# Token-wise norm sums, one joint norm for two, pooled groups in descending order, and a part of the gate rows on ScalarE

**Profile.** One profiled execution on the slowest core, in us unless ns is written; L12 is line 12 of the kernel. 1 busy time (PEld: TensorE's weight loads), 2 busy tenths in 40 slices (PEclk: granted clock), 3 DMA queues, 4 the chain that ended last, 5 costly groups with the idle time before them and its releaser, 6 DMA issues.

```text
span 2450.4 us, 38168 instructions
## 1 busy us (share of the span) xinstructions
PE 2337.9 (95%) x13568; PEld 1301.9 (53%) x13568; DVE 1705.9 (70%) x2984; ACT 1053.0 (43%) x1496; POOL 602.6 (25%) x490
## 2 busy tenths in 40 slices
PE   7999889999999998999999999988999989999998
PEld 3446765555555566655555555563454444443454
DVE  5326665668899989987988888868353448776235
ACT  4265333666666665544333333344422223332233
POOL 0000461476678641123322222104000010000001
PEclk9999899999999999999999999999999999999998
DMA  5200002487789768889999999913233222222221
GB/s 178 78 26 1 1 20 85 161 285 285 290 297 334 248 218 333 332 316 360 383 359 361 362 362 362 371 55 105 85 112 103 100 90 92 97 102 95 103 86 52
DMA packets 164871, 470.79 MB, mean 192 GB/s; under 512 B 17616, under 2 KB 70736, under 8 KB 163984
## 3 DMA queue, kind: packets, MB, share of 16 engines
q1 hardware_dynamic: 109312, 289.59, 34.1%
q0 software_dynamic: 36864, 134.23, 14.7%
q10 hardware_dynamic: 18576, 45.36, 4.9%
HBM read 421.67 MB, written 47.45 MB: 191 GB/s over the span
## 4 chain that ended last, share of the span: by engine, by line
PE 78%; DVE 12%; issue 4%; POOL 3%; ACT 2%; DMA 1%; DVEq 1%; SPq 0%; POOLq 0%; ACTq 0%
PE psum L536 24%; PE psum L537 23%; PE psum L538 23%; DVE arena L2046 3%; POOL arena L680 2%; PE psum L426 1%; DVE arena L510 1%; DVE arena L2084 1%; DVE arena L2081 1%; DVE arena L2085 1%; DMA arena<-in_urows,arena 1%; PE psum L886 1%; PE psum L860 1%; DVEq L1971 1%; DVE arena L2082 0%
## 5 line engine op out<-in xcount | busy, mean ns | idle before, releaser
L536 PE MATMUL psum<-arena 128*128 128x384 f16 (+2 forms) x3648 | 1261.4, 347 | 36.4 <-DVE arena L467 13.2
L537 PE MATMUL psum<-arena 128*128 128x384 f16 (+2 forms) x3648 | 1264.4, 347 | 0.0
L538 PE MATMUL psum<-arena 128*128 128x384 f16 (+2 forms) x3648 | 1257.8, 346 | 0.0
L536 PEld LDWEIGHTS psum<-arena 128*128 128x128 f16 x3648 | 354.0, 97 | 368.5 <-issue 50.7
L538 PEld LDWEIGHTS psum<-arena 128*128 128x128 f16 x3648 | 353.8, 97 | 324.0 <-issue 8.2
L537 PEld LDWEIGHTS psum<-arena 128*128 128x128 f16 x3648 | 353.6, 97 | 312.0 <-issue 8.3
L510 DVE SCALAR_TENSOR_TENSOR arena<-arena 128x1024 f16<-128x1024 f32 x216 | 268.1, 1244 | 296.5 <-ACT arena L497 296.0
L497 ACT ACTIVATE arena<-arena 128x1024 f16<-128x1024 f32 x216 | 226.1, 1050 | 255.9 <-PE psum L538 243.8
L1635 ACT ACTIVATE arena<-arena 128x1024 f16<-128x1024 f32 x128 | 135.3, 1057 | 297.6 <-PE psum L538 279.6
L516 POOL TENSOR_TENSOR arena<-arena 128x1024 f16<-128x1024 f32 x104 | 214.0, 2058 | 108.3 <-ACT arena L505 107.2
L2352 POOL DMA_INDIRECT arena<-in_v,arena x128 | 133.6, 1044 | 354.8 <-DVE arena L2057 322.5
(11 more groups left out here) (252 smaller groups left out, 2223.4 us busy)
## 6 DMA issues: line engine op xcount, KB each, us to landing
arena<-in_w SPq DMA_DIRECT2D x320, 512.0 KB, 3.5
arena<-in_v SPq DMA_DIRECT2D x128, 512.0 KB, 6.1
early_activations<-arena ACTq DMA_DIRECT2D x124, 192.0 KB, 4.7
arena<-early_activations SPq DMA_DIRECT2D x124, 192.0 KB, 6.0
gate_matrix<-arena ACTq DMA_DIRECT2D x5, 4096.0 KB, 15.9
arena<-gate_matrix SPq DMA_DIRECT2D x32, 640.0 KB, 8.0
arena<-in_xT SPq DMA_DIRECT2D x4, 512.0 KB, 6.8
arena<-in_urows,arena POOLq DMA_INDIRECT x128, 6.7
```

Of the source, the lines that this page charges most:

```text
L536: nc.tensor.matmul(ps, a_h, b_h, start=first, stop=False)
L537: nc.tensor.matmul(ps, a_h, b_l, start=False, stop=False)
L538: return nc.tensor.matmul(ps, a_l, b_h, start=False, stop=last)
```

**Starting point.**

| what | value |
|---|---|
| time, median of 3 (lowest, highest) | 2453.91 us (2451.82, 2454.67) |
| the profiled execution's own time, its span | 2452.19 us, 2450.4 us |
| TensorE busy | 2337.9 us, 95% |
| VectorE, ScalarE, GpSimd busy | 70%, 43%, 25% |
| 0 to 36 us (first norm): TensorE busy | 21.77 us |
| 880 to 1078 us (gate stage): TensorE, VectorE, ScalarE busy | 178.19, 186.11, 101.09 us |
| 1078 to 1605 us (expert output): TensorE busy | 526.37 of 527 us |
| 1605 to 1645 us (two norms): TensorE busy | 33.29 of 40 us |
| 1645 to 1700 us (pooling): TensorE, VectorE busy | 46.54, 49.18 of 55 us |

**Computes.**

```python
x = first_block(...)     # rmsnorm ln1, attention and linear attention, w_out;
                         # rmsnorm ln2, h += peer_ffn(hn): 16384 experts = 128 slabs x 128 rows,
                         # 8 heads pick 16 each; at its end: return rmsnorm(h, final_norm_w)
h = rmsnorm_2(x, mix_norm)                     # the second block begins with another norm
z = h @ w_in                                   # pool, u and v, gates
y_a = pool_mixer(z_pool) @ w_branch_a          # 4 groups, running means over 2, 4, 8, 16 tokens
y_b = u * mixed(rmsnorm_2(v)) @ w_branch_b     # spatial gating, u and v after gelu
x = x + (g_a * y_a + g_b * y_b) @ w_out
x = x + conv_ffn(rmsnorm_2(x, ffn_norm))
x = x + sigmoid(rmsnorm_2(x, ple_norm) @ w_ple_gate) * (p @ w_ple)
return rmsnorm_2(x, final_norm)
```

**Change tried.** Norm sums become token-wise: the squares are the stationary operand and a narrow selector of 4 to 9 columns moves, so that sum, root and reciprocal are held as tokens on partitions x 4 (or 5) columns, and the spread broadcasts such a column. In the first norm VectorE adds five of the eight squared chunks first. The norms `final1` and `mixn` become one: one set of squares with two weightings, both inverse roots from it; six of the eight sums stand in the last expert slab, and the scaling of X for `final1` moves into the pooling stage. The pooled chunks go in descending order, and the first half of the gating values is computed between the pooling projection and the pooled product. Half of one of the four one-hot products of an octet is made by ScalarE, one token at a time.

```diff
@@ Norm.sum
-                    for t in range(TT):
-                        last = nc.tensor.matmul(bank(self.b, P), strip[:, 96 - 32 * t:96 - 32 * t + P],
-                                                self.sq[:, c, t * P:(t + 1) * P], start=first and t == 0,
-                                                stop=c == KC - 1 and t == TT - 1)
+                for t in (0, *range(TT, self.tiles), *range(1, TT)):
+                    rows = P if t < TT else M
+                    w = wpick[:, c, 6 - 2 * t:14 - 2 * t] if self.double else pick[:, TT - t:TT - t + self.n]
+                    last = nc.tensor.matmul(bank(self.sums, self.n)[0:rows], self.squares[:, c, t * P:t * P + rows], w,
+                                            start=first and t == 0, stop=end and t == TT - 1)
@@ Norm.spread
+                for at, b in ((TT, self.b), (0, self.b - 1)) if self.double else ((0, self.b),):
+                    for t in range(self.tiles):
+                        rows = P if t < TT else M
+                        last = nc.tensor.matmul(psum[:, b * 512 + t * P:b * 512 + t * P + rows],
+                                                self.inv[0:rows, at + t:at + t + 1].to_broadcast([rows, P]),
+                                                ident[0:rows, 0:rows], start=True, stop=True)
+                    last.then_inc(spread_done, 1)
@@ Norm.dve
+                if self.double:
+                    dve.wait_ge(ss_done, self.i + 1)
+                    s1, s2 = (bank(self.sums, self.n)[:, j:self.n:2] for j in range(2))
+                    dchain.link(nc.vector.tensor_scalar(moments[:, 0:TT], s1, EPS, None, ALU.add))
+                    dchain.link(nc.vector.scalar_tensor_tensor(out=moments[:, TT:2 * TT], in0=moments[:, 0:TT], scalar=EPS,
+                                                               in1=s2, op0=ALU.mult, op1=ALU.add))
+                    nc.vector.reciprocal(self.std, moments).then_inc(std_done, 1)
@@ TensorE, last expert slab and behind it
                     if last:
                         nc.tensor.transpose(bank(c, P, ND), own_sum[0][:, cols], ident).then_inc(own_turned, 1)
+                        if c >= 2:
+                            n4.sum(pe, c - 2)
...
-            n3 = Norm("final1", 0)
-            for c in range(KC):
-                n3.sum(pe, c)
-            n3.spread(pe)
-
-            n4 = Norm("mixn", 7)
-            for c in range(KC):
+            for c in (KC - 2, KC - 1):
                 n4.sum(pe, c)
             n4.spread(pe)
...
+            pe.wait_ge(final1_out, KC)
+            gating_values(N_SV)
+            pe.wait_ge(zpool_out, KC)
+            for n in range(N_WP, N_SV2):
...
+            pe.wait_ge(v_out, TT)
+            gating_values(N_SV2)
@@ ScalarE, gate stage
+            def low_half(e):
+
+                b = e % 2
+                act.wait_ge(hot_slab_out, e + 1)
+                wait(act, g_done, e * 2 - 2)
+                for j in range(OCT // 2, OCT):
+                    tok = e * OCT + j
+                    last = nc.scalar.activation(hot_low[b][:, j // QUAD, :, j % QUAD],
+                                                hot_slab[b][:, j // QUAD, :, j % QUAD], ACT.Copy,
+                                                scale=idxT[:, 2, tok:tok + 1])
+                last.then_inc(low_out, 1)
...
                     cuts.upto(N_U + e + (i + i // 4 + (i % 4 == 3)) // 2 + 3)
+                    if t * OCT + i + 1 < GT * OCT:
+                        low_half(t * OCT + i + 1)
                     for half in range(2):
                         act.wait_ge(g_done, t * (2 * OCT) + (2 * i + half + 1))
@@ ScalarE, behind the pooling projection
+            gating_values_out(N_SV, 0)
+            for n in range(N_WP, N_SV2):
                 cuts.upto(n + 3)
@@ VectorE
+            n1 = Norm("ln1", 6)
+            n1.add_squares(dve, nc.vector)
...
-                nc.vector.tensor_tensor(hot_low[b], hot_slab[b], col(gatel), ALU.mult).then_inc(hot_out, 1)
+                half = OCT // QUAD // 2
+                nc.vector.tensor_tensor(hot_low[b][:, 0:half], hot_slab[b][:, 0:half], col(gatel)[:, 0:half],
+                                        ALU.mult).then_inc(hot_out, 1)
...
+                if n == N_POOL:
+                    dve.wait_ge(spread_done, n4.i + 2)
+                    for cc in range(KC):
+                        nc.vector.scalar_tensor_tensor(out=X[:, cc, 0:T], in0=X[:, cc, 0:T], scalar=f1[:, cc:cc + 1],
+                                                       in1=bank(n4.b - 1), op0=ALU.mult,
+                                                       op1=ALU.mult).then_inc(final1_out, 1)
```

More of the change, by code:

```diff
@@ L49 @@
 N_POOL = N_U + NK
-N_WP = N_POOL + 8
-N_SV = N_WP + 4
-N_SU = N_SV + 8
+N_SV = N_POOL + 8
+N_WP = N_SV + 4
+N_SV2 = N_WP + 4
+N_SU = N_SV2 + 4
 N_GA = N_SU + 8
@@ L158, in build @@
         perm = base.take(P)
-        strip = base.take(P + 96)
+        pick = base.take(TT + 5)
+        wpick = v3(base.take(KC * 14), KC)
+        w12 = base.take(KC)
+        moments = base.take(2 * TT)
         strip8 = base.take(P + 120)
@@ L375, in build, with __init__ @@
         class Norm:
-            def __init__(self, name, b):
+            def __init__(self, name, b, sums=None):
                 self.i = NORMS.index(name)
[L380 to L383, removed]
+                self.b, self.sums = b, b if sums is None else sums
+                self.w, self.meta, self.double = VEC[name], name == "ln1", name == "mixn"
+                self.cut = name != "final2"
                 self.cols = TM if self.meta else T
[L386 to L389, removed]
+                self.tiles = TT + 1 if self.meta else TT
+                self.n = 2 * TT if self.double else self.tiles
+                self.lo, self.hi = ADDED.get(name, (KC, KC))
+                self.before = sum(ADDED[x][1] - ADDED[x][0] for x in NORMS[:self.i] if x in ADDED)
+                self.sq = nsq1 if self.meta else nsq
+                self.squares = xsq if self.double else self.sq
+                self.std = (nstd1 if self.meta else nstd)[:, 0:self.n]
+                self.inv = (ninv1 if self.meta else ninv)[:, 0:self.n]
             def square(self, c):
-                nc.scalar.activation(self.sq[:, c, 0:self.cols], X[:, c, 0:self.cols],
+                nc.scalar.activation(self.squares[:, c, 0:self.cols], X[:, c, 0:self.cols],
                                      ACT.Square).then_inc(sq_act, 1)
@@ L412, in sum @@
                 first = c == 0
-                if self.pooled is not None and c < FIRST:
-                    if c < FIRST - 1:
+                if self.lo <= c <= self.hi:
+                    if c < self.hi:
                         return
-                    pe.wait_ge(squares_added, (self.pooled + 1) * (FIRST - 1))
-                    c, first = 0, True
+                    pe.wait_ge(squares_added, self.before + self.hi - self.lo)
+                    c, first = self.lo, self.lo == 0
                 else:
@@ L429, in sum @@
[L429 to L454, removed]
+                end = c == KC - 1 or c == self.lo and self.hi == KC - 1
@@ new lines, in add_squares, with spread @@
+            def add_squares(self, eng, op):
+                for c in range(self.lo + 1, self.hi + 1):
+                    eng.wait_ge(sq_act, self.i * KC + c + 1)
+                    if c > self.lo + 1:
+                        eng.wait_ge(squares_added, self.before + c - self.lo - 1)
+                    op.tensor_tensor(self.sq[:, self.lo, 0:self.cols], self.sq[:, self.lo, 0:self.cols],
+                                     self.sq[:, c, 0:self.cols], ALU.add).then_inc(squares_added, 1)
+            def spread(self, pe):
+                pe.wait_ge(inv_done, self.i + 1)
+                for at, b in ((TT, self.b), (0, self.b - 1)) if self.double else ((0, self.b),):
[5 more added lines that the diff above has]
+                    last.then_inc(spread_done, 1)
@@ L775, in _ @@
             pe.wait_ge(lam_step, 1)
-            nc.tensor.matmul(bank(2, 2), ones[0:DH, :], LAMP[0:DH, :], start=True, stop=True).then_inc(lam_step, 1)
-            pe.wait_ge(consts_in, 208)
-            pe.wait_ge(std_done, 1)
+            nc.tensor.matmul(bank(2, 2), pick[0:DH, TT:TT + 1].to_broadcast([DH, P]), LAMP[0:DH, :], start=True,
+                             stop=True).then_inc(lam_step, 1)
+            n1.spread(pe)
             def rope_swap(n):
+                if n == 0:
+                    pe.wait_ge(consts_in, 192)
                 pe.wait_ge(rope_in, n + 1)
@@ L1141, in _ @@
                 spilled(e)
+            n4 = Norm("mixn", 7, sums=0)
             def expert_output(n, s, first=False, last=False):
@@ L1184, in _, with gating_values @@
                     chunk(pe, n, slot(n), bank(n % 4))
[L1185 to L1200, removed]
+            def gating_values(lo):
                 for g in range(4):
-                    n = N_SV + 4 * half + g
+                    n = lo + g
```

(53 more changed lines are left out.)

159 lines of the change are left out of this document (84 added, 75 removed).

**Estimate beforehand.** TensorE was taken as busy for 95% of the span, so only its waits could be won; 11 + 12 + 4 + 4 + 5 = 36 us gave 2418 us, expected between 2406 and 2430.

**Effect.** Change in run time: -0.31%.

The changed kernel takes 2444.44 us (median of 19 runs, 2434.94 to 2453.52), the kernel before 2452.14 us (median of 19, 2446.95 to 2456.15). The ratio is 0.9969, with a 95% interval from 0.9956 to 0.9982: 7.7 us or 0.3% faster, where 36 us were forecast. The mean granted clock of TensorE went from 0.983 to 0.980.

What follows compares the result with a forecast made beforehand.

Steps and rivals of the forecast that it cites:

- The four other norms win 4 us: Norms other than first and joint: 0.8 us each on the reciprocal and a little on the root, 4 us together.
- Count 11 us: Gate stage: VectorE loses about 14 us of product work; 11 us counted, as ScalarE's cuts and evictions queue behind a wait.
- the rival that they stand in series with the products: Gate stage: ScalarE's four small activations in series with each octet add 58 us, kernel about 2473 us; chance of slower 0.03.
- One norm for two between the experts and the second block, forecast 12 us: Between experts and second block: one of two rounds of squares, sums, root, reciprocal and spread goes, 12 us won.
- moving them into the last slab alone brings little: Joint norm: sums moved into the last slab still take TensorE's time, so the move alone brings little.
- The pooled groups in descending order with gating values put in between, forecast 5 us: Pooling: new order hides the 7.7 us wait, Gelus just ahead of pooled outputs return 2 to 3 us; 5 us won.
- The first norm, forecast 4 us: First norm: 3.45 us reciprocal shrinks, VectorE takes over some sums, against a spread of 1 to 2 us; 4 us won.

**Why the forecast was wrong.**

The forecast was 2418 us, with 2406 to 2430 as its range; measured were 2444.44 us, 7.7 us faster than before instead of 36. The direction held, the size did not. The main cause is that two costs which the forecast didn't have ate most of what the change won. By the traces the joint norm and the new order won 18.0 us, about as forecast, the gate stage of the experts 4 us and not 11, and the first norm up to 4. Against that, buffers that had moved in memory took back 10 to 14 us, and the sums of one norm, the one ahead of the last block's gate product, another 6. The changed kernel with 7 unused words in its memory plan and with 128 instead of 4 columns moving in the sums of that norm takes 2428.5 us, 23.7 us less than the kernel before on the same chip; with neither, the change wins 7.7.

**Put at nothing: the addresses.** The forecast priced instructions and waits and took the new small tables as free. They are 137 words where the table that they replace had 224, so all behind them moved by 87 words, 348 bytes. In the changed kernel GpSimd's cuts of 128x1024 then take 2199 ns instead of 2058 and ScalarE's evictions of the gate rows 720 instead of 617. It is shown from both sides: with 7 unused words, which bring every buffer back to its place within 64 bytes, the changed kernel took 2434.0 us, 18.2 us less than the kernel before beside it, and the durations were 2059 and 602 ns; with one unused word the kernel before took 14.4 us more, with 2206 and 733 ns. Of the eleven kernels profiled, the eight with an odd shift (by 1, 9, 137 or -87 words) show the slow cuts (2196 to 2220 ns), and the three with a shift of nothing or of a multiple of 64 bytes the fast ones (2056 to 2059). All four odd shifts are one word more than a multiple of 16 bytes, and no shift by two words or by 16 bytes was tried, so that the odd number itself is what matters, and not the place within 16 bytes, isn't shown. The address costs the change 10 us by the differences to the kernel before and 14 by the ratios (0.9969 and 0.9912), the larger of the two costs. With the joint norm and the new order alone the kernel was 10.2 us faster, though its two stretches won 17.5: it too had its buffers moved, by 137 words.

The cost is seen best in the query heads, where GpSimd makes the low halves: 372.9 us in the kernel before, 376.4 in the changed one, 377.8 with the one word; 370.3 to 372.9 us in the three kernels with fast cuts, 374.6 to 383.0 in the eight others. Of the 3.5 us of the changed kernel 1.2 are longer waits of TensorE and 2.3 the same instructions at a lower clock: the granted clock stood at 1.2 GHz once in this stretch in the three, and two or three times in seven of the eight. The value slabs add 1 us. VectorE's product of 128x1024 f32 in the heads grew as well, from 1545 to 1550 ns in the three to 1638 to 1755 in the eight; whether by its own address or because GpSimd works beside it for longer isn't shown. The rest of the cost was not traced further.

**"The four other norms win 4 us": a step that failed in sign.** They lost some 5.6 us: the stretches with them show 0.1 won at the second norm, 0.4 lost at the norm ahead of the up product, 6.4 lost at the norm ahead of the gate product and 1.1 won at the end. In the norm ahead of the gate product all 64 sum instructions stand alone, one behind the other. With 4 columns moving the granted clock falls to the 1.2 GHz level inside them and they take 11.40 us instead of 7.41, and the first products behind run at that level too. Put alone into the kernel before, this form took 11.41 us; in all five traces with it the stretch is 37.0 or 37.1 us, in the six with 128 columns moving 30.5 or 30.6 us. With the squares still stationary and 128 columns moving the sums took 7.41 us at the full clock, and the kernel 2440.1 us, 13.8 us less than the kernel before beside it. So the columns matter, not which operand is loaded. The forecast saw a smaller root and reciprocal and left the time of the sums as it was. Fewer columns don't make the sums shorter even at the full clock: in the last slab the sums of one chunk take 0.96 us with 8 columns moving, and 7.41 us for eight chunks with 128 is 0.93 each. One result stays open: with all four norms put back to 128 columns the kernel won nothing in its median (2443.96 us), though its stretch shows the 6.5 us.

**"Count 11 us" in the gate stage, for half of one of four products moved from VectorE to ScalarE: a term mis-sized; it was about 4.** The products took 6.2 us less (185.0 to 178.8), but 2.0 us were added ahead of the first one, as it now waits for ScalarE's first piece. VectorE was relieved of 12.6 us, not 14: a whole product took 719 ns, not the 0.68 us of the forecast, and half of it 456. And its wait for ScalarE's weight cuts grew from 9.1 to 14.7 us: ScalarE, at 151.3 of 178.8 us, comes to its cuts later, and VectorE's low cut needs the high cut first. The 192 small activations took 62.9 us, where some 50 were reckoned; the rival that they stand in series with the products, which would have made the kernel slower, did not come. With two tokens of eight on ScalarE instead of four the stage took 180.0 us, so the second half of the shift won 1.2 us. The forecast named this queue and took 3 us off for it; of the 12.6 us 8 were lost. Faster evictions alone didn't help: 178.7 us at 602 ns each.

**One norm for two between the experts and the second block, forecast 12 us: right, 12.5.** One round of squares, sums, root and reciprocal is gone; the first projection product comes 11.1 us earlier, and 1.4 us more are a piece of lower clock that fell elsewhere. In the seven other traces with this norm the stretch is 26.9 to 28.2 us, so 11.3 to 12.6 us shorter. TensorE still does all the sums itself; that moving them into the last slab alone brings little was argued, and not tried. **The pooled groups in descending order with gating values put in between, forecast 5 us: right, 5.5**, with the wait of 7.7 us down to 2.1; the stretch takes 98.3 or 98.4 us in all eight kernels with it. **The first norm, forecast 4 us: 4.0 in this pair of traces, but in part by luck.** A reciprocal shorter by 3.26 us pays for a spread of 2.61 us, where 1 to 2 were reckoned. A changed kernel with the first norm put back (some loads behind its own in another order) needed 37.1 us for the same stretch instead of 39.4, as the clock rose earlier in its sums; the seven with the new norm took 35.4 to 36.7. So the norm itself is worth 0.4 to 1.7 us by that kernel, and 2.3 to 4.3 us by the three with the old norm and the old loads (39.0 to 39.7 us); how much of it was the clock's phase stays open.

**Open.** In attention the trace of the changed kernel shows 6.0 us more than that of the kernel before. Changed kernels that are the same up to there took 223.0 us in one execution and 228.8 in another, so it is no fixed cost of the change. Whether the earlier start makes the longer case more frequent was not settled: the three traces of kernels with the first norm and the loads ahead of it as before the change all had the shorter one, and of the eight others three. The 19 runs of the changed kernel spread over 18.6 us and those of the kernel before over 9.2, which would fit; but the kernel before with one unused word spread over 19.6 us in 11 runs, so the spread may as well come from the addresses.

**What to carry to other kernels.**

A change of a few words in the memory plan is a change of its own: keep the start of large buffers where it was, or at the same place within 64 bytes, as was enough here, and compare the mean duration of untouched instructions in the two traces before explaining a total. A busy TensorE is not a TensorE at full clock; look at the granted clock where many instructions with few moving columns stand alone, and try a wider moving operand if it falls: here it cost nothing (0.93 us a chunk with 128 columns, 0.96 with 8) and kept the clock. When work goes from a full engine to a half idle one, ask what the first still waits for from the second.

**What the runs showed of the hardware.**

A shift of 4 bytes made GpSimd's contiguous subtraction of 128x1024 7% slower (2058 to 2206 ns) and ScalarE's eviction of 128x512 with runs of four f32 words 19% slower (617 to 733 ns), while VectorE's low cut of the same 128x1024 stayed at 1.22 us (1218 ns before, 1221 in the changed kernel). For the eviction the Trainium skill, "SBUF — State Buffer", section "Specifications (TRN2)", has a rule that fits: lines are 16 bytes and want two or more hits each for full bandwidth. The buffer that it writes starts at word 27734 of the kernel's memory before, and at 27735 with the one word. If that memory starts on such a line, a run of four words lies two and two in its lines before, and one and three with the word. The traces agree with the sign (617 and 733 ns); why a contiguous row pays too isn't shown here.

The granted clock fell within a piece of work in which TensorE was shown as busy without a gap (4 moving columns), and did not with 128 columns and the same loads (11.40 and 7.41 us). And identical instructions met the clock differently from one execution to the next (0.98 and 0.94 in the same stretch of attention). On the latter the Trainium skill, "TensorE: Matmul & The Clock Gate", section "What's actually happening", says that the gate's schedule runs free and does not start anew with the kernel, so that the same kernel changes level at different instructions; by that rule, a difference of a few us in one pair of traces need not be a cost of the change, and the runs agree: 223.0 and 228.8 us for the same instructions.
